# Half-width products and a transposed U in the levels of a delta-rule solve

### Which function is being tuned?

```python
def step(s, inp):
    qc, kc, vc, bc, gc = inp
    gam = jnp.cumsum(gc, axis=-1)
    ...
    m = eye + bc[..., :, None] * (kc @ kt) * d_strict
    w = lax.linalg.triangular_solve(m, kc * (bc * jnp.exp(gam))[..., None], left_side=True, lower=True, unit_diagonal=True)
    u = lax.linalg.triangular_solve(m, vc * bc[..., None], left_side=True, lower=True, unit_diagonal=True)
    v_new = u - w @ s
    o = (qc * jnp.exp(gam)[..., None]) @ s + ((qc @ kt) * d_incl) @ v_new
    ...
```

### What was edited?

Level l only alters the columns of X whose bit l is 0 (the left halves of the blocks that it merges). Z and the correction of X are now made for these columns alone, side by side: 64 columns instead of 128 (16 instead of 32 in the sample block). The operand X is read in place with a stride, and VectorE subtracts into the strided columns. U is not corrected any more: after each level TensorE transposes X into PSUM, and ScalarE copies that to SBUF as the new U. X is therefore also corrected in the last level.

```diff
+    def left(buf, g, h, n, l):
+        v = buf[g][0:n, :, 0:n] if h is None else buf[g][0:n, h:h + 1, 0:n]
+        v = v.rearrange("p h (x two f) -> p h x two f", two=2, f=1 << l)[:, :, :, 0, :]
+        return v if h is None else v.rearrange("p h x f -> p (h x) f")
+
+    def half_bank(g, i, n):
+        return ps[0:n, 4 * g + i, 0:HEADS * n // 2].rearrange("p (h t) -> p h t", h=HEADS)
...
 delta_act
-        for l in range(1, dl.levels):
+        for l in range(1, dl.levels + 1):
             for g in GROUPS:
-                act.wait_ge(dl_z.sem, dl_z.at(dl.lev(l, g)))
-                nc.scalar.activation(dZ[g][0:n, :, 0:n], bank(g, 0, n, n), ACT.Copy).then_inc(dl_zc.sem, 1)
+                if l > 1:
+                    act.wait_ge(dl_ut.sem, dl_ut.at(dl.lez(l - 1, g)))
+                    nc.scalar.activation(dU[g][0:n, :, 0:n], bank(g, 2, n, n), ACT.Copy).then_inc(dl_uc.sem, 1)
+                if l < dl.levels:
+                    act.wait_ge(dl_z.sem, dl_z.at(dl.lev(l, g)))
+                    nc.scalar.activation(dZ[g][0:n, :, 0:n // 2], half_bank(g, 0, n), ACT.Copy).then_inc(dl_zc.sem, 1)
...
 delta_dve
-                if l < dl.levels - 1:
-                    nc.vector.tensor_tensor(dX[g][0:n, :, 0:n], dX[g][0:n, :, 0:n], bank(g, 1, n, n), ALU.subtract)
-                nc.vector.tensor_tensor(dU[g][0:n, :, 0:n], dU[g][0:n, :, 0:n], bank(g, 2, n, n), ALU.subtract).then_inc(dl_xu.sem, 1)
+                x_left = left(dX, g, None, n, l)
+                nc.vector.tensor_tensor(x_left, x_left, half_bank(g, 1, n).rearrange("p h (x f) -> p h x f", f=1 << l),
+                                        ALU.subtract).then_inc(dl_xu.sem, 1)
         for g in GROUPS:
...
+            dve.wait_ge(dl_ut.sem, dl_ut.at(dl.lez(dl.levels - 1, g)))
             nc.vector.tensor_tensor(dr[g][0:n], dvn[g][0:n], bank(g, 3, P, n), ALU.subtract).then_inc(dl_r.sem, 1)
...
 delta_pe
+        def transpose_x(l, g):
+            pe.wait_ge(dl_xu.sem, dl_xu.at(dl.lev(l, g)))
+            for h in range(HEADS):
+                ins = nc.tensor.transpose(bank(g, 2, n, n)[:, h, :], dX[g][0:n, h, 0:n], ident[0:n, 0:n])
+            ins.then_inc(dl_ut.sem, 1)
+
         for l in range(1, dl.levels):
             for g in GROUPS:
+                if l > 1:
+                    transpose_x(l - 1, g)
...
-                    ins = nc.tensor.matmul(bank(g, 0, n, n)[:, h, :], dBl[l % 2][g][0:n, h, 0:n], dX[g][0:n, h, 0:n], start=True, stop=True)
+                    ins = nc.tensor.matmul(half_bank(g, 0, n)[:, h, :], dBl[l % 2][g][0:n, h, 0:n], left(dX, g, h, n, l), start=True, stop=True)
...
+                if l > 1:
+                    pe.wait_ge(dl_uc.sem, dl_uc.at(dl.lez(l - 1, g)))
                 for h in range(HEADS):
-                    if l < dl.levels - 1:
-                        nc.tensor.matmul(bank(g, 1, n, n)[:, h, :], dU[g][0:n, h, 0:n], dZ[g][0:n, h, 0:n], start=True, stop=True)
-                    ins = nc.tensor.matmul(bank(g, 2, n, n)[:, h, :], dZ[g][0:n, h, 0:n], dU[g][0:n, h, 0:n], start=True, stop=True)
+                    ins = nc.tensor.matmul(half_bank(g, 1, n)[:, h, :], dU[g][0:n, h, 0:n], dZ[g][0:n, h, 0:n // 2], start=True, stop=True)
                 ins.then_inc(dl_xz.sem, 1)
         for g in GROUPS:
+            transpose_x(dl.levels - 1, g)
+        for g in GROUPS:
             pe.wait_ge(dl_r.sem, dl_r.at(dl.e(g)))
-            pe.wait_ge(dl_xu.sem, dl_xu.at(dl.lev(dl.levels - 1, g)))
+            pe.wait_ge(dl_uc.sem, dl_uc.at(dl.lez(dl.levels - 1, g)))
```

More of the change, by code:

```diff
@@ L428, in build @@
     dl_xu = sig("dl_xu")
+    dl_ut = sig("dl_ut")
+    dl_uc = sig("dl_uc")
     dl_ks = sig("dl_ks")
```

### What does the profiler show before the change?

One profiled execution on the slowest core, in us unless ns is written; L12 is line 12 of the kernel. 1 busy time (PEld: TensorE's weight loads), 2 busy tenths in 40 slices (PEclk: granted clock), 3 DMA queues, 4 the chain that ended last, 5 costly groups with the idle time before them and its releaser, 6 DMA issues.

```text
span 2768.5 us, 46753 instructions
## 1 busy us (share of the span) xinstructions
PE 2548.6 (92%) x19582; PEld 2468.6 (89%) x19582; DVE 1134.5 (41%) x1413; ACT 865.0 (31%) x1047; POOL 332.8 (12%) x309
## 2 busy tenths in 40 slices
PE   6999999999949999999999999999888829999997
PEld 6999999888949999999999998898878719999996
DVE  4333223655644333223333324773544363333323
ACT  3333221333113333223333223542322223333221
POOL 2111000000401111000111000000344101111000
PEclk9999999999669999999999999999999759999998
DMA  3222223222002222222222222222000002222221
GB/s 111 91 91 77 82 84 110 87 76 75 1 23 77 79 87 91 72 95 76 91 91 88 72 88 81 77 77 70 1 1 1 9 8 76 84 83 91 87 84 44
DMA packets 190370, 193.12 MB, mean 70 GB/s; under 512 B 4762, under 2 KB 188190, under 8 KB 190265
## 3 DMA queue, kind: packets, MB, share of 16 engines
q1 hardware_dynamic: 177440, 180.50, 20.3%
q10 hardware_dynamic: 12192, 9.12, 1.1%
q0 software_dynamic: 640, 2.10, 0.2%
HBM read 185.60 MB, written 6.10 MB: 69 GB/s over the span
## 4 chain that ended last, share of the span: by engine, by line
PE 86%; DVE 6%; issue 4%; POOL 2%; ACT 1%; DMA 1%; ACTq 0%; POOLq 0%; SPq 0%; DVEq 0%
PE ps L482 74%; PE ps L1383 2%; PE ps L1924 1%; PE ps L1923 1%; DVE db L762 1%; POOL dBl L1815 1%; PE ps L1910 1%; PE ps L754 1%; PE ps L1492 1%; PE ps L1476 1%; DVE hb L762 0%; DMA raw<-ffn_w_in 0%; PE ps L525 0%; PE ps L1001 0%; DVE wl L467 0%
## 5 line engine op out<-in xcount | busy, mean ns | idle before, releaser
L482 PE MATMUL ps<-xh,wh 128*128 128x272 f32 x3776 | 792.6, 291 | 0.0
L482 PE MATMUL ps<-xl,wh 128*128 128x272 f32 x3776 | 783.9, 289 | 0.0
L482 PE MATMUL ps<-xh,wl 128*128 128x272 f32 x3776 | 779.8, 288 | 0.0
L467 DVE TENSOR_TENSOR wl<-raw,wh 128x2048 fp32r<-128x2048 f32 (+1 forms) x174 | 390.2, 2242 | 558.8 <-ACT wh L462 557.9
L482 PEld LDWEIGHTS ps<-xh,wh 128*128 128x128 f32 x3776 | 594.4, 189 | 19.5 <-issue 15.4
L482 PEld LDWEIGHTS ps<-xh,wl 128*128 128x128 f32 x3776 | 595.0, 189 | 0.0
L482 PEld LDWEIGHTS ps<-xl,wh 128*128 128x128 f32 x3776 | 594.5, 189 | 0.0
L462 ACT ACTIVATE wh<-raw 128x2048 fp32r<-128x2048 f32 (+1 forms) x174 | 325.2, 1869 | 349.8 <-PE ps L482 343.5
L482 PE MATMUL ps<-hh,wh 128*128 128x272 f32 x1408 | 292.5, 290 | 11.7 <-DVE hl L604 11.7
L482 PE MATMUL ps<-hl,wh 128*128 128x272 f32 x1408 | 293.2, 290 | 0.0
L482 PE MATMUL ps<-hh,wl 128*128 128x272 f32 x1408 | 291.9, 289 | 0.0
(11 more groups left out here) (306 smaller groups left out, 2455.9 us busy)
## 6 DMA issues: line engine op xcount, KB each, us to landing
raw<-ffn_w_in SPq DMA_DIRECT2D x88, 1024.0 KB, 5.0
raw<-ffn_w_out SPq DMA_DIRECT2D x32, 1024.0 KB, 5.1
raw<-odd_w_in SPq DMA_DIRECT2D x16, 1024.0 KB, 5.6
raw<-even_w_in SPq DMA_DIRECT2D x14, 1024.0 KB, 5.0
raw<-ffn_w_out SPq DMA_DIRECT2D x16, 768.0 KB, 4.4
raw<-even_w_out SPq DMA_DIRECT2D x4, 1024.0 KB, 5.1
raw<-odd_w_out SPq DMA_DIRECT2D x4, 1024.0 KB, 5.0
xnat<-x_prompt SPq DMA_DIRECT2D x1, 2048.0 KB, 9.0
```

Of the source, the lines that this page charges most:

```text
L467: nc.vector.tensor_tensor(wl[slot][:, 0:kt, :], raw[slot][:, 0:kt, :], wh[slot][:, 0:kt, :].bitcast(F32), ALU.subtract).then_inc(lo_done.s ...
L482: ins = nc.tensor.matmul(ps[:, 2 * pe_out + b, 0:TH], w, r[:, rk, b * TH:(b + 1) * TH], start=first and a == 0, stop=last and a == 2)
```

### What were the times without the change?

| what | value |
|---|---|
| time, median of 3 runs | 2770.52 us |
| time of the profiled execution | 2770.3 us |
| span of the profiled execution | 2768.5 us |
| TensorE busy | 2548.6 us, 92% of the span |
| VectorE busy | 1134.5 us, 41% |
| ScalarE busy | 865.0 us, 31% |
| GpSimd busy | 332.8 us, 12% |
| TensorE busy in the delta stage, 1945 to 2205 us | 223.06 of 260 us |
| Z products (L1910), 128 tokens, x384 | 56.0 us busy |
| corrections of X (L1923), 128 tokens, x320 | 62.2 us busy |
| corrections of U (L1924), 128 tokens, x384 | 70.0 us busy |

### What was expected?

TensorE was taken to set the pace in the delta blocks' levels. About 26 us saved over four levels in four blocks, less 8 us for the clock, made it 17 to 18 us faster: 2753 us, range 2741 to 2812.

### What happened to the run time?

The edit cost 0.84% of the run time.

| what | before | after |
|---|---|---|
| time, median of 4 runs | 2770.57 us (2768.11 to 2770.78) | 2793.24 us (2790.49 to 2796.5) |
| span of the profiled execution | 2768.5 us | 2788.7 us |
| TensorE records | 19582 | 19438 |
| TensorE busy | 2548.6 us | 2585.7 us |

The kernel became slower: the ratio of the times is 1.0084, with a 95% interval of 1.0067 to 1.0102. TensorE runs fewer instructions and is busy 37 us longer.

A forecast was written before the change was run, and what follows sets the result against it.

The forecast's parts named there:

- The saving at the upper clock: Levels of the four 128-token delta blocks: 48 to 40 TensorE instructions plus a wait saved, 6.17 to about 4.5 us per level.
- one wait less: In each level, the wait of about 0.6 us for the second group's U subtraction goes, covered by the other group's work.
- The sum over four levels of four blocks, 26 us: Delta blocks: four levels gain 1.65 us each in four blocks, about 26 us; level 1 and the last level excluded.
- halving the columns saves nearly nothing: Z and X products: 64 columns save nothing over 128, as weight loads set the pace, about 0.11 us each.
- what the clock takes back: Clock may stay low through level 2 in about two blocks, 8.7 instead of 4.5 us there: 8 us lost.
- The rival that was named: Clock at half through all levels: 8.7 us each, blocks about 15 us longer, 2830 us, or 2800 if half do; slower 0.37.

### Why was the prediction wrong?

The prediction was 2753 us with a range of 2741 to 2812 us; 2793.24 us lies in that range, but on the other side of the time before (2770.57 us): slower, not faster.

**The saving at the upper clock was right for a level.** It was put at 6.17 to about 4.5 us, from 48 to 40 instructions and one wait less. In the first block of the changed kernel a level took 4.36 us, and with the products back at full width 4.55 us. The wait for the subtraction of U is gone. The sum over four levels of four blocks, 26 us, was not reached in any run: with the products back at full width the four blocks became 20.4 us shorter (240.91 to 220.48 us).

**That halving the columns saves nearly nothing was right.** 16 instructions of the correction of X follow each other in 1.84 us at 128 columns (1964.28 to 1966.12 with the full columns put back) and in 1.78 us at 64 (1966.88 to 1968.66 with the change kept and filler products added). The Trainium skill, "TensorE: Matmul & The Clock Gate", section "Back-to-back issue gap", says that the spacing of matmuls in a stream of loads and matmuls is set by both. The trace agrees that the matmul's columns alone do not set it: halving them moved the spacing from 0.115 us per instruction only to 0.111 us.

**The step that failed is what the clock takes back.** The prediction said that the clock may stay low through level 2 in about two blocks, and put 8 us on it. In the trace of the changed kernel it fell at level 1 in all four blocks. In the first it was back during level 3; in the other three it stayed at 0.50 until the product with the state (sprompt, 16 instructions of 128 columns, ahead of the fifth correction), and levels 3 and 4 there took 8.32 us each. Over the four blocks it cost 38 us or more, as the next paragraph works out. The step took from the trace before that the clock was back after dense 128-column work, but not that the change removes the full-width products from levels 1 to 4: what was left were transposes in groups of four between half-wide products.

**The main cause of the slowdown is this clock: with half-wide products it stayed at its lower level through most of the levels.** Over the four blocks the granted clock went from 0.98 to 0.75 and the time from 240.91 to 261.23 us, 20.3 us, as much as the whole span grew. With the products back at full width and the transposes kept, the clock was 0.96, the blocks took 220.48 us and the kernel 2749.31 us. With the change kept whole and 16 products of 128 columns per block added whose result nothing uses, the clock was 0.93, the blocks took 223.15 us and the kernel 2743.57 us, 50 us less than the change alone (2793.24 - 2743.57). The low clock so costs 38 us or more in the four blocks (261.23 - 223.15; the fillers take time too), and where the upper level mostly holds the change gains 18 us even with the fillers (240.91 - 223.15). The traced execution with fillers is the longest of five, so where the other 12 of the 50 us lie is not shown.

**The rival that was named had the mechanism; that its 2800 us lies near the 2793.24 us is in part luck.** It said 2800 us if half of the blocks ran at the lower clock throughout, each about 15 us longer, and left out what the other half would save. What happened were three blocks of four at the lower clock into level 5, each 7 to 8 us longer, and one up to level 3, which became 2.9 us shorter. The rival was given as the less likely case, though another stage of the kernel before (HGRN) already showed 79 half-wide instructions in a row at 0.50.

The Trainium skill, the same page, section "What's actually happening", says that "the default state is throttled, and activity releases the throttle". The run with fillers agrees: products were added, nothing else was changed, and the granted clock of the four blocks was 0.93 in place of 0.75. The same page, section "Why this matters for your kernels", advises to keep TensorE busy without idle gaps; here the third block ran 36.78 us at 0.50 with TensorE busy throughout, and the measurement decides.

Not tried: the half-wide columns without the transposes, since the correction of U by products needs Z at full width; and strided reads apart from half-wide products. So it is not shown which of the two, width or stride, kept the clock low, nor why it came back in level 3 of the first block, with only transposes and half-wide products since its fall.

### What carries over to other kernels?

Fewer moving columns can save next to nothing (0.19 us of 4.55 us per level here) and can cost the clock; here full columns were the safer form, even though half of them are multiplied for nothing. Read the granted clock of the stretch that a change touches, look at what TensorE ran in the trace before the clock rose, and ask whether the change removes that work. Here the useful part was the cheap transpose in place of a product: without the half-wide columns it made the kernel 0.7% faster (2749.31 us). The half-wide columns with fillers took 2743.57 us; the intervals of the two ratios to the kernel before overlap (0.9914 to 0.9948 and 0.9886 to 0.9919).

### What did the hardware show that was not expected?

The same instructions ran at either level of the clock. Level 4 of the changed kernel's first block ran at 1.00 in 4.36 us, and levels 3 and 4 of its second block at 0.50 in 8.32 us each, without a difference in the work. With fillers ahead of level 2, the levels behind them kept 1.00 in all four blocks. Added work can therefore shorten a stretch: 16 unused products (32 records) in the second block took it from 67.15 to 54.57 us.
